# Expert steps placed anew among the stages of a decoder trunk: other cost shares for the delta rule, the stick-breaking heads, the norms, the queries and the output projection

### What is the reference?

```python
for i in range(DEPTH):                                   # DEPTH = 2
    p = x @ w_in                                         # projections
    mix = gated_deltanet(...) if i % 2 == 0 else stick_breaking(...)
    mem_o = memory_attention(qm, mem, w_kv[i])
    y = jnp.concatenate([mix, mem_o], axis=-1) @ w_out[i]
    x = layer_norm(DN_ALPHA * x + y, ln_mix_g[i], ln_mix_b[i])
    f = peer(x, peer_w_q[i], peer_keys[i], peer_u[i], peer_v[i])
    x = layer_norm(DN_ALPHA * x + f, ln_ffn_g[i], ln_ffn_b[i])

# in peer, for each block of 128 tokens, after the routing (eb: 32 experts a token, gb: their gates)
h = jnp.einsum('td,ted->te', xb, u_tab[eb])
act = jax.nn.gelu(h, approximate=False) * gb
return jnp.einsum('te,ted->td', act, v_tab[eb])
```

### Which lines change?

Only the shares that weight the costs are changed. The computation, the instructions and the amount of data moved stay as they are; the expert steps stand between other groups in the engines' programs.

```diff
     SHARE = {
-        "ktok": 0.7, "vtok": 0.7, "bcb": 0.7, "bcg": 0.7, "seg": 0.7, "kq": 0.7, "kk": 0.7, "T0": 0.7, "w": 0.7, "u": 0.7,
-        "P": 2.3, "TPU": 2.3, "ws": 0.85, "o": 0.85, "ds": 0.85, "oss": 0.85,
-        "ms": 1.5, "mpT": 1.5, "mo": 1.5,
-        "norm_g": 1.44, "norm_b": 1.44, "xT": 0.71, "qry": 1.7,
+        "ktok": 0.5, "vtok": 0.5, "bcb": 0.5, "bcg": 0.5, "seg": 0.5, "kq": 0.5, "kk": 0.5, "T0": 0.5, "w": 0.5, "u": 0.5,
+        "P": 1.7, "TPU": 1.7, "ws": 0.6, "o": 0.6, "ds": 0.6, "oss": 0.6,
+        "ms": 1.5, "mpT": 1.5, "mo": 1.5, "out": 1.25,
+        "norm_g": 0.3, "norm_b": 0.3, "xT": 0.0, "qry": 1.3,
     }
-    STICK_SHARE = (3.4, 2.15)
+    STICK_SHARE = (3.1, 2.0)
```

### What does the profiler show before the change?

One profiled execution on the slowest core, in us unless ns is written; L12 is line 12 of the kernel. 1 busy time (PEld: TensorE's weight loads), 2 busy tenths in 40 slices (PEclk: granted clock), 3 DMA queues, 4 the chain that ended last, 5 costly groups with the idle time before them and its releaser, 6 DMA issues. The chain is left out here.

```text
span 2845.3 us, 26333 instructions
## 1 busy us (share of the span) xinstructions
PE 2335.9 (82%) x10436; PEld 1886.0 (66%) x10436; DVE 1683.5 (59%) x2458; ACT 526.9 (19%) x927; POOL 751.6 (26%) x554
## 2 busy tenths in 40 slices
PE   7999999999788879799966667699887959067778
PEld 7888888788667768587855556588776847023233
DVE  1233331255888766857468876555787776855552
ACT  0422220113322220111023210110344001000101
POOL 1000000001323213412336532002454334154441
PEclk9999999899998889799988878699998969589998
DMA  4422215346877669866999989348999987299995
GB/s 184 148 89 72 77 52 192 111 153 240 349 290 262 260 250 391 342 246 265 385 395 360 384 347 393 125 174 343 396 350 373 364 356 304 112 406 422 378 422 234
DMA packets 92585, 782.36 MB, mean 275 GB/s; under 512 B 10224, under 2 KB 10288, under 8 KB 10416
## 3 DMA queue, kind: packets, MB, share of 16 engines
q0 software_dynamic: 73728, 536.90, 47.5%
q1 hardware_dynamic: 18736, 243.78, 21.8%
HBM read 772.25 MB, written 8.39 MB: 274 GB/s over the span
## 5 line engine op out<-in xcount | busy, mean ns | idle before, releaser
L1760 DVE CUSTOM_DVE_ANT_0 UR<-UR,X 128x2048 f32<-128x2048 f32 x256 | 587.1, 2296 | 252.2 <-DMA UR<-in_peer_u,idx 245.8
L653 PE MATMUL banks<-XT,W 128*128 128x256 f32 x3072 | 676.2, 383 | 6.4 <-ACT XT L1107 6.4
L653 PEld LDWEIGHTS banks<-XT,W 128*128 128x128 f32 x3072 | 589.5, 192 | 92.9 <-issue 11.8
L607 POOL DMA_INDIRECT UR<-in_peer_u,idx x256 | 374.1, 1461 | 1043.2 <-DVE gate L1750 752.4
L607 POOL DMA_INDIRECT VR<-in_peer_v,idx x256 | 366.2, 1431 | 979.8 <-DVE VR L1784 762.4
L1784 DVE SCALAR_TENSOR_TENSOR VR<-VR,coef 128x2048 f32<-128x2048 f32 x186 | 437.0, 2350 | 151.7 <-DMA VR<-in_peer_v,idx 137.9
L1036 PE MATMUL acc<-VR,diag 128*128 128x512 f32 x512 | 241.1, 619 | 154.4 <-DMA VR<-in_peer_v,idx 146.0
L661 PE MATMUL banks<-W,MIX 128*128 128x256 f32 x1536 | 341.0, 385 | 17.0 <-DVE MIX L1567 9.5
L661 PEld LDWEIGHTS banks<-W,MIX 128*128 128x128 f32 x1536 | 295.5, 193 | 62.9 <-issue 21.9
L1036 PEld LDWEIGHTS acc<-VR,diag 128*128 128x128 f32 x512 | 96.5, 196 | 294.6 <-issue 246.1
L720 PE MATMUL acc<-XT,W 128*128 128x256 f32 x1024 | 266.3, 407 | 0.0
(11 more groups left out here) (223 smaller groups left out, 2292.5 us busy)
## 6 DMA issues: line engine op xcount, KB each, us to landing
W<-in_gdn_chunks SPq DMA_DIRECT2D x28, 2048.0 KB, 7.8
W<-in_sb_chunks SPq DMA_DIRECT2D x28, 2048.0 KB, 10.8
W<-in_out_chunks SPq DMA_DIRECT2D x32, 1536.0 KB, 8.2
W<-in_query_chunks SPq DMA_DIRECT2D x16, 2048.0 KB, 11.2
W<-in_kv_chunks SPq DMA_DIRECT2D x8, 2048.0 KB, 7.9
X<-in_x SPq DMA_DIRECT2D x3, 2048.0 KB, 9.6
UR<-in_peer_u,idx POOLq DMA_INDIRECT x256, 10.5
VR<-in_peer_v,idx POOLq DMA_INDIRECT x256, 9.4
```

What stands on the lines that cost most here:

```text
L607: pool.indirect_dma_start(ring[:, n % RING, :], None, rows, bass.IndirectOffsetOnAxis(idx[:, u % 2, t, s:s + 1], 0)).then_inc(landed[n % R ...
L653: last = pe.matmul(sub(ps, 2)[:, b, :], w[:, k, b * P:b * P + P], src[:, k, :], start=(k == 0), stop=(k == kt - 1))
L1760: dve.tensor_tensor_reduce(a, a, X[:, TU * UNITS[u][1] + k // SLOTS, :], 1.0, 0.0, ALU.mult, ALU.add, hdot[:, gi, k % GROUP:k % GROUP + 1] ...
```

### What were the times without the change?

| | |
|---|---|
| median of 3 runs | 2845.44 us (2844.02 to 2849.13) |
| the profiled execution: its time, its span | 2847.36 us, 2845.3 us |
| PE, DVE, ACT, POOL busy | 82%, 59%, 19%, 26% of the span |
| DMA | 782.36 MB, mean 275 GB/s |
| of it gathers (software_dynamic) | 536.90 MB in 512 gathers |
| granted TensorE clock, mean | 0.902 |
| DVE waiting for UR gathers, for VR gathers | 245.8 us, 137.9 us |

### What happened to the run time?

Slower: a run takes 1.2% more time than it did.

The changed kernel takes 2880.82 us (median of 4 runs, 2876.68 to 2884.56) against 2844.99 us (4 runs): 1.0123 times as long, 95% interval 1.0103 to 1.0142. It is 36 us slower where 4 us faster was forecast, and lies above the range.

A forecast was written before the change was run, and what follows sets the result against it. It took VectorE to hold unit 1's delta rule and DMA the output projections and unit 2's heads. Unit 1 -6 us, unit 2 +3, unit 3 about 0 or -1 summed to -4 us: 2841 us, between 2822 and 2859.

The forecast's parts named there:

- 4 slots fewer in the delta rule save 15 us of VectorE's 19, the fuller projection costs 3: Unit 1: four slots leaving the delta rule free 19 us of VectorE, 15 on the path; the fuller projection adds 3 us.
- Output projection to routing costs 6 us net, for the norm gives 10 back, and the queries more: Unit 1: 5 more slots delay the output projection some 27 us; norm returns about 10, queries more, leaving +6 us.
- 27 less 10 had been forecast: Unit 1, output projection and norm: some 27 us of held-back weights and evictions, about 10 us returned in the norm.
- A slot beside the output projection costs 5.4 us, for the DMA queues are full: Unit 1's output projection: DMA is at 0.94 and 391 GB/s, so a slot's 2.1 MB takes 5.4 us.
- Unit 2 costs 3 us, unit 3 nothing: Unit 2: DMA-bound heads and output projection gain nothing, idle norm costs +3 us; unit 3: shorter queries pay, about 0, perhaps -1.
- 6 us less forecast: Unit 1 as a whole: delta rule saving 15 us, output projection to routing +6, fuller projection +3, so -6 us.
- The sentence on the other side, at 2860 us: Strongest counter-case: three saturated output projections stretch by all they are given, queries return nothing, about 2860 us; slower overall 0.33.

### Why was the prediction wrong?

The main cause of the measured outcome: the new placement within unit 1, the second half of the DeltaNet layer, makes the 36 us. With unit 1's shares put back and those of the other units left changed, the kernel took 2849.87 us against 2847.59 us, ratio 1.0001 (0.9982 to 1.0020). In unit 1 the slots left places where they had filled VectorE's waits, and went to a stretch that got longer by their full price: projection and delta rule together saved nothing (442.8 us and 442.9 us), output projection and norm grew by 27.8 us, and of that only 2.5 us came back before unit 2.

**"4 slots fewer in the delta rule save 15 us of VectorE's 19, the fuller projection costs 3."** This step failed first. VectorE lost 17.6 us of work in the delta rule, and the stage went from 324.7 us to 319.8 us; the projection grew by 5.0 us. That VectorE is on the path there was right in part: with half of its work for a slot in the kernel before, the stage fell to 291.8 us, while with half the bytes of each gather it stayed at 324.8 us. But the work taken out was worth 0.28 us for each us, not 0.8, because 12.7 us of it turned into idle time. Of that, 12.0 us are VectorE's wait for TensorE's products in the 20 levels of the inverse (2.0 us before, 14.0 us after). Before, the shares had put one whole slot ahead of VectorE's subtractions in each of the 20 levels; after, 14 levels have only half a slot there. The number of slots alone does not explain it: with only unit 1's delta-rule shares put back, 47 steps (two make a slot) stood in these levels as before, 3 levels were short, and the wait was 10.5 us. That the place within the levels causes the wait is argued from these kernels; no run moved that place alone.

**"Output projection to routing costs 6 us net, for the norm gives 10 back, and the queries more."** The cost was right, the netting was not. Output projection and norm grew by 27.8 us, where 27 less 10 had been forecast. The norm gave nothing back: from the last eviction of the output projection to the first matmul of the queries it is 34 us in both kernels, and VectorE ends 7 slot instructions in it before and 6 after. Queries to routing shrank from 79.3 us to 61.9 us, more than forecast, but behind unit 1's queries TensorE has another 55 us of memory projections, which wait for no slot. Before, VectorE ended its second routing at 1307.9 us, only 2 us behind the end of those (1306.0 us), so the slots beside the queries had been nearly free. After, TensorE is the later one, and unit 2's projection starts 30.4 us late, 14.9 us more than the routing. Unit 3, which has no memory projections behind its queries, is the contrast: its queries began 15.9 us later counted from its projection, and queries to the end gave 18.4 us back. The Trainium skill (PSUM — Partial Sum Buffer, "Engine vs sequencer instructions") calls VectorE's queue strict FIFO, and the trace agrees: with the output projection's matmuls over at 1157 us, the evictions at 1161 us and 1176 us stand behind slots that wait for gathers, and the one at 1187 us behind two slots that VectorE works through without a wait.

**"A slot beside the output projection costs 5.4 us, for the DMA queues are full."** Right in size, and in part for another reason. The changed kernel has 11 more steps there and took 27.8 us longer, 5.1 us for a slot; with the output projection's share put back it has 6 more steps and took 15.7 us longer, 5.2 us for a slot (counted on these steps alone, as the steps that left the norm gave nothing back). With half the bytes of each gather in both kernels their difference fell from 35.8 us to 20.8 us; with half of VectorE's work for a slot it did not fall (43.2 us). So some 15 us hang on bytes. Output projection and norm still grew by 18.0 us with half the bytes and the DMA engines at 0.73, which is what VectorE's work there grew by (17.9 us): once the bytes are cheap, VectorE's 4.6 us for a slot is the longer of the two. The Trainium skill (DMA: Bandwidth & Descriptors, "Anatomy of one DMA — SWDGE (gpsimd) path") gives a DMA issued from GpSimd a fixed part of about 2.0 us beside its bytes. Landing took 6.1 us with half the bytes against 10.5 us and 9.4 us (the dot product's and the sum's gathers), less than half gone, which agrees in sign; these times hold other transfers in flight too, so they do not single that part out.

**"Unit 2 costs 3 us, unit 3 nothing."** Right as to their own placement: with unit 1 put back, unit 2 took 3.2 us more than before and unit 3 about 1 us less. In the changed kernel, where unit 2 starts late, it took 9.3 us more (576.3 us against 567.0 us), and unit 3 gave back 2.6 us.

Together, in the two profiled executions: 5.1 us in unit 0, which holds no slot and differs by as much between executions, 25.3 us in unit 1 (6 us less forecast), 9.3 us in unit 2, 2.6 us less in unit 3, so 37.1 us. The sentence on the other side, at 2860 us, was nearest: its output projection did stretch by all it was given and its queries returned next to nothing, and it still fell 21 us short.

What stays open: how the loss divides between the emptied levels of the delta rule and the crowded output projection. Each group of shares put back alone left most of the loss (output projection 33.6 us, norms 35.5 us, unit 1's delta rule 31.9 us, unit 1's queries 24.4 us over the kernel before), and in each of them levels stayed short of a slot and at least 30 steps stood beside the output projection, against 24 before. The first two of these edits moved unit 3's slots as well: with the output projection's share back, 15.8 us of its loss is in unit 3. The number of steps due by the queries does not order the kernels: with that share back it was 122 against 121 before, and the queries began 22.8 us later all the same, counted from those of unit 0. The interplay of places with the rings of 3 buffers wasn't tried.

### What carries over to other kernels?

A busy share, even of 81%, doesn't say what a piece of work costs: work that fills an engine's wait for another engine is free, and taken out it leaves the wait. So before moving background work, list that engine's waits in the stage, and see which of them the work covers; where it stands within a chain of dependent steps matters as much as how much of it there is. Time given back behind a stage counts only if the engine that starts the next stage was waiting for it; follow each engine to the next common start, here TensorE through the memory projections. And where shares are normalised, putting one back moves the others: change one unit at a time. Here two of three were neutral and the third held the whole loss.

### What did the runs show of the hardware?

Gathers of 512 KB instead of 1 MB landed in 6.1 us instead of about 10, in the same count, and the kernel took 135.5 us less. Halving the length of VectorE's two slot instructions (2296 to 1225 ns and 2350 to 1283 ns) took off nearly as much, 116.8 us, although the waits for gathers grew by 146 us on the dot product. Bytes and vector time each limit other stretches of the kernel: the delta rule took 324.8 us with half the bytes and 291.8 us with half the vector work (324.7 us with neither), and from the last unit's scores to the end it took 362.8 us and 412.1 us (430.7 us with neither).
